# A two-layer hybrid decoder step: rows turned on TensorE, relu and square on ScalarE, first-layer weights cast DRAM to DRAM

### What is the reference?

```python
z = x @ w_in                       # 1024 x 2576, split among four mixers
y_a = a_b * conv3(a_c * a_h)       # short gated convolution
y_b = norm(gla(q, k, v, decay)) * g * silu(z_g)   # gated linear attention, state carried
y_c = silu(LN(conv31(c_a * sigmoid(c_g)) + b))    # Conformer convolution
y_d = u * (tril(Ws) @ LN(v) + b)   # gMLP, chunks of 128 tokens
x = LN(ALPHA * x + concat(y_a, y_b, y_c, y_d) @ w_out)
x = LN(ALPHA * x + relu(x @ w_ff1) ** 2 @ w_ff2)  # 1024 -> 4096 -> 1024
```

### Which lines change?

- Layer-2 input: the transposing DMAs go. The sync queue loads bf16 rows of `xb1` into a ring of three buffers `xst`; new mixer steps `xt` turn a chunk with eight TensorE transposes, and ScalarE copies the result to `xbM`. The first two chunks are turned late in the mixer of the block before, one after it has been filled further, the others at its end.
- Finished layer-1 rows are cast to bf16 by ScalarE into `castx` (in `xbF`), and the sync queue stores them to `xb1`; GpSimd's cast store goes.
- `f1`: ScalarE takes the relu in place in PSUM and then squares every tile; VectorE's share of the squares and the ring go. The PSUM bank comes free after the square.
- Weight tiles 5 to 22 of the first layer are cast DRAM to DRAM into `wc` by GpSimd's queue, one every third mixer step of block 0 from the first `lr` on, at most six under way, and block 0 loads them from there.
- With it: seven `acc` buffers instead of six; the last norm of a block (`ma`, `mb`) moves behind the first output projections of the next block; the loads of block 0's residual tiles and of the norm vectors move from the start into its mixer; the constants that place mixer steps among forward steps are set anew.

```diff
-NACC = 6
+NACC = 7
-M_FROM, M_TO = 0.042, 0.916
+M_FROM, M_TO = 0.1, 0.914
...
+    turned = [Step("M", "xt", b + 1, c, cost=8 * cols(128)) for c in range(chunks(b + 1))] if NSB <= b + 1 < NBLK else []
+    out += turned[:2]
     add("ot", npp - 1, cost=4 * cols(128))
     fill(len(todo))
+    out += turned[2:3]
...
-    return out
+    return out + turned[3:]
...
+            if b and (c, ch) in ((0, 1), (1, 0)):
+                out.append(Step("F", "mb" if c else "ma", b - 1, chunks(b - 1) - 1))
...
-    add("ma", nch - 1)
-    add("mb", nch - 1)
+    if b == NBLK - 1:
+        add("ma", nch - 1)
+        add("mb", nch - 1)
...
-M_LAG = {'on': 1950, 'sd': 868, 'ds': 2409, 'o': 101}
-F_LAG = {'f1': 289, 'xf': 2273, 'f2': 2265}
+M_LAG = {'on': 1591, 'sd': 758, 'ds': 1876, 'o': 2411, 'xt': 124, 'gt': 513, 'df': 843}
+F_LAG = {'f1': 299, 'xf': 695, 'f2': 2614}
...
+IMAGED = [5, 6] + list(range(7, 23))
+IMAGE_AT = [s for s in ORDER if s.b == 0 and s.stream == "M" and s.n >= 0 and s.ordinal and PLACE[("lr", 0, 0, 0, 0, 0)].n <= s.n][::3]
...
 # TensorE
+                if name == "xt":
+                    u = s.ordinal - 1
+                    pe.wait_ge(D["xst%d" % (u % 3)], 16 * (u // 3 + 1))
+                    bank_free(s)
+                    for fc in range(8):
+                        i = pe.transpose(psb(s).c(fc * 128, 128), xst[u % 3].c(fc * 128, 128), identb.c(0, 128))
+                    i.then_inc(S["pe_m"], 1)
...
 # ScalarE
+                if name == "xt":
+                    ready(s)
+                    act.activation(xbM.ap(s.i * 128, [[NTX, 8], [1, 128]]), psb(s).ap(0, [[128, 8], [1, 128]]), AF.Copy).then_inc(S["xt"], 1)
...
+                elif name == "mb" and l == 0:
+                    act.wait_ge(S["mb"], s.ordinal)
+                    act.activation(castx[s.i].c(0, 1024), acc_of(b, s.i).c(0, 1024), AF.Copy).then_inc(S["mc"], 1)
...
-                    act.activation(sring[u % 2].c(0, s.t), ps(s).c(0, s.t), AF.Relu).then_inc(S["f1"], 1)
-                    if s.j % 2 == 0:
-                        act.wait_ge(S["f1"], s.ordinal)
-                        act.activation(hbuf.c(s.j * NTX + s.k, s.t), sring[u % 2].c(0, s.t), AF.Square).then_inc(S["ha"], 1)
+                    act.activation(ps(s).c(0, s.t), ps(s).c(0, s.t), AF.Relu).then_inc(S["f1"], 1)
+                    act.wait_ge(S["f1"], s.ordinal)
+                    act.activation(hbuf.c(s.j * NTX + s.k, s.t), ps(s).c(0, s.t), AF.Square).then_inc(S["ha"], 1)
...
 # VectorE
-                elif name == "f1":
-                    if s.j % 2 == 1:
...
-                        dve.tensor_tensor(hbuf.c(s.j * NTX + s.k, s.t), sring[u % 2].c(0, s.t), sring[u % 2].c(0, s.t), ALU.mult).then_inc(S["hd"], 1)
...
 # GpSimd
-                elif name == "mb" and b < NSB:
...
-                    pool.dma_start(out=xchunk(xb1_d, b, s.i), in_=acc_of(b, s.i).c(0, 1024)).then_inc(D["accx%d" % (k % NACC)], 16)
...
+                if id(s) in IMAGE_AT:
+                    ti = IMAGE_AT[id(s)]
+                    i = IMAGED.index(ti)
+                    src, n = w_src(0, ti)
+                    pool.wait_ge(*pe_of(s))
+                    if i >= 6:
+                        pool.wait_ge(D["cz%d" % (i % 6)], 16 * (i // 6))
+                    pool.dma_start(out=dap(wc_d, ti * 128 * WCOLS, [[WCOLS, 128], [n, 8], [1, n]]), in_=src).then_inc(D["cz%d" % (i % 6)], 16)
...
 # SyncE
+                if w[0] < NSB and w[1] in IMAGED:
+                    i = IMAGED.index(w[1])
+                    sp.wait_ge(D["cz%d" % (i % 6)], 16 * (i // 6 + 1))
...
-                        sp.dma_start_transpose(out=xbM.ap(c * 128, [[NTX, 8], [1, 128]]), in_=xchunk(xb1_d, b - NSB, c)).then_inc(D["xt%d" % p], 16)
+                if b < NSB:
+                    sp.wait_ge(S["mc"], at("mb", b, c))
+                    sp.dma_start(out=xchunk(xb1_d, b, c), in_=castx[c].c(0, 1024)).then_inc(D["xb1s"], 16)
...
-            for c in range(MCH):
-                load_acc(0, c)
-            norms(0, 0)
-            norms(1, 0)
...
+                if b == 0 and name in ("g", "q") and s.j == 0:
+                    for c in range(3):
+                        if name == "g":
+                            load_acc(0, 3 * s.i + c)
+                    if name == "q":
+                        norms(s.i, 0)
```

More of the change, by code:

```diff
@@ L269, in forward_steps @@
                         add("mb", c - 1)
-    add("ma", nch - 1)
-    add("mb", nch - 1)
-    return out
-M_LAG = {'on': 1950, 'sd': 868, 'ds': 2409, 'o': 101}
-F_LAG = {'f1': 289, 'xf': 2273, 'f2': 2265}
+    if b == NBLK - 1:
+        add("ma", nch - 1)
+        add("mb", nch - 1)
+    return out
+M_LAG = {'on': 1591, 'sd': 758, 'ds': 1876, 'o': 2411, 'xt': 124, 'gt': 513, 'df': 843}
+F_LAG = {'f1': 299, 'xf': 695, 'f2': 2614}
 FREED = {
[1 row of a table removed]
[1 row of a table added]
     "lr": "lr", "gt": "gt", "v": "v", "g": "g", "ah": "ah", "ac": "ac", "q": "q", "k": "k", "ab": "ab", "c3": "c3",
     "kt": "kt", "sc": "sc", "ds": "ds", "o": "on", "ot": "ot", "sd": "sd",
[1 row of a table removed]
[1 row of a table added]
 }
 VECTOR_SIGNAL = {n: n for n in "da dn df dg wst cg cq cn gs v q k km ac c3 sc ds or on ot sq sd op la lb f2 f3 ma mb".split()}
-VECTOR_SIGNAL.update({"cv": "cb", "f1": "hd"})
-SCALAR_SIGNAL = {n: n for n in "dv du ca cv cs cl cy lr ge g ah ab kt xf".split()}
-SCALAR_SIGNAL.update({"cg": "cgt", "gt": "gl", "op": "oq", "f3": "fq", "lb": "lc"})
+VECTOR_SIGNAL.update({"cv": "cb"})
+SCALAR_SIGNAL = {n: n for n in "xt dv du ca cv cs cl cy lr ge g ah ab kt xf".split()}
+SCALAR_SIGNAL.update({"f1": "ha", "cg": "cgt", "gt": "gl", "op": "oq", "f3": "fq", "lb": "lc"})
 ADJACENT = ("df", "ds", "sd", "sq")
@@ L380, in ring_free @@
     return name, at(name, p.b, p.i, p.j)
[L384 to L391, removed]
 MSEQ = [(b, ti) for b in range(NBLK) for ti in (WD, WC, WV, WH, WB, 6) if not (b == 0 and WV <= ti <= WB)]
@@ L398, with cast_in @@
 NMR, NFR = 2, 3
+IMAGED = [5, 6] + list(range(7, 23))
+IMAGE_AT = [s for s in ORDER if s.b == 0 and s.stream == "M" and s.n >= 0 and s.ordinal and PLACE[("lr", 0, 0, 0, 0, 0)].n <= s.n][::3]
+IMAGE_AT = {id(s): IMAGED[i] for i, s in enumerate(IMAGE_AT[:len(IMAGED)])}
+assert len(IMAGE_AT) == len(IMAGED)
+def cast_in(w):
+    return w[0] == 0 and w[1] not in IMAGED
 def tile_name(s):
@@ L547, in build_program @@
         lng = [sb("lng%d" % i, 2048, F32) for i in range(2)]
+        castx = [Buf(xbF.t, xbF.pstride, 1024 * i, 1024) for i in range(MCH)]
         castb = [Buf(hbuf.t, hbuf.pstride, 1024 * i, 1024) for i in range(MCH)]
-        sring = [sb("sring%d" % i, TW, F32) for i in range(2)]
         diagA = sb("diagA", 6 * 128, BF16)
@@ L588, in build_program @@
         stas = sb("stas", 64, F32)
-        SCR = 28160
+        SCR = 27648
         scr_b = st.enter_context(nc.sbuf_tensor("scr", [128, SCR // 2], BF16))
@@ L608, in build_program @@
         r32 = [scr(R0 + 1536 * i, TW, F32) for i in range(4)]
-        wst = scr(R0 + 4096, 1024, F32)
+        xst = [scr(2048 * i, 1024, BF16) for i in range(3)]
         ssb = [scr(R0 + 2048 * i, 1024, BF16) for i in range(2)]
@@ L615, in build_program @@
         stcs = scr(C0, 960, F32)
+        wst = scr(C0, 1024, F32)
         csq = scr(C0 + 3072, 2 * TW, BF16)
@@ L625, in build_program @@
         on = [scr(C0 + 8192 + 1024 * i, 512, BF16) for i in range(2)]
-        reds = scr(C0 + 10240, 128, F32)
-        cst = scr(C0 + 9216, 316, F32)
+        reds = scr(C0 + 6144, 128, F32)
+        cst = scr(C0 + 6144, 316, F32)
         qs = [Buf(gCs.t, gCs.pstride, 512 * i, 512) for i in range(2)]
@@ L640, in psb @@
             return Buf(pst_b, 8192, 1024 * i, 1024)
-        names = ("dv da dp dn vt du df wst dg ca cgt cg cv cb cs cq cln cl cn cy lr gt gl gs ge v g q k km ah ac ab c3 "
-                 "kt sc ds os or opw on ot sq sdm sd op oq la lp lb lc xf f1 ha hd f2 f3 fq ma mp mb "
+        names = ("xt dv da dp dn vt du df wst dg ca cgt cg cv cb cs cq cln cl cn cy lr gt gl gs ge v g q k km ah ac ab c3 "
+                 "kt sc ds os or opw on ot sq sdm sd op oq la lp lb lc xf f1 ha f2 f3 fq ma mp mb mc "
                  "consts ngb pe_m pe_f pe_so dvc").split()
         S = {n: st.enter_context(nc.semaphore(n)) for n in names}
-        dnames = ("xin0 xin1 xins xt0 xt1 xt2 cM0 cM1 cF0 cF1 cF2 wM0 wM1 wF0 wF1 wF2 stM0 stM1 stF0 stF1 stF2 "
-                  "nx0 nx1 nx2 nx3 lng0 lng1 "
+        dnames = ("xin0 xin1 xins xst0 xst1 xst2 cM0 cM1 cF0 cF1 cF2 wM0 wM1 wF0 wF1 wF2 stM0 stM1 stF0 stF1 stF2 "
+                  "xb1s nx0 nx1 nx2 nx3 cz0 cz1 cz2 cz3 cz4 cz5 lng0 lng1 "
                   "ident cvec rmask hm4 bmk trilb sblkb tokm gw2 dlng dbias wstl stcl stal stgl "
                   "nvs nas nap ngp ngs ncp nco ncn").split()
-        dnames += ["%s%d" % (n, i) for n in ("accin", "accst", "accx") for i in range(NACC)]
+        dnames += ["%s%d" % (n, i) for n in ("accin", "accst") for i in range(NACC)]
```

(84 more changed lines are left out.)

### What did one profiled run look like?

The page is one execution under the profiler, slowest core; times in us unless marked ns, Lnnn a source line. Parts: engine busy times, 40 slices in busy tenths (PEclk is TensorE's granted clock), DMA queues, the critical chain, the costliest instruction groups (busy, mean ns, idle before and its releaser), DMA issues.

```text
span 1908.6 us, 34595 instructions; the slowest of 8 cores (1888.1 to 1908.6 us)
## 1 busy us (share of the span) xinstructions
PE 1636.1 (86%) x10698; PEld 980.9 (51%) x10698; DVE 917.8 (48%) x2029; ACT 677.5 (35%) x1474; POOL 142.0 (7%) x178
## 2 busy tenths in 40 slices
PE   2698899998699981837999988999987999887996
PEld 1354455553466640414676644555535666444664
DVE  1446532356732351728334576323577323676335
ACT  0142535322445220304353335353235452235323
POOL 1002000012100010111000010000001000000000
PEclk9798899999899995978999998999998999998998
DMA  9935465699439899494488483122382222233332
GB/s 193 217 95 78 124 164 100 146 197 247 167 96 141 162 126 156 82 206 133 105 165 179 129 226 112 67 89 70 109 246 91 93 89 87 83 102 142 133 117 94
DMA packets 122544, 255.66 MB, mean 134 GB/s; under 512 B 35408, under 2 KB 92768, under 8 KB 104160
## 3 DMA queue, kind: packets, MB, share of 16 engines
q1 hardware_dynamic: 64800, 196.24, 32.2%
q0 software_dynamic: 57568, 57.22, 23.4%
HBM read 253.53 MB, written 73.07 MB: 171 GB/s over the span
## 4 chain that ended last, share of the span: by engine, by line
PE 70%; DMA 10%; DVE 8%; issue 6%; SPq 4%; ACT 1%; another core or an unknown queue 1%; POOL 1%; DVEq 0%; POOLq 0%; ACTq 0%
PE pst L922 24%; PE pst L931 19%; PE pst L712 12%; PE pst L781 6%; SPq L1527 4%; DMA xb<-s_acc 4%; PE pst L723 2%; DVE s_acc L1104 2%; PE pst L907 2%; DMA s_xbM<-xpt 2%; DMA s_acc<-x 1%; DMA s_mr<-wc 1%; DMA s_acc<-xp 1%; DMA s_fr<-wc 1%
## 5 line engine op out<-in xcount | busy, mean ns | idle before, releaser
L922 PE MATMUL pst<-s_xbF,s_fr 128*128 128x384 bf16 (+2 forms) x3584 | 513.3, 298 | 50.8 <-DMA s_fr<-wc 37.7
L931 PE MATMUL pst<-s_fr,s_hbuf 128*128 128x512 bf16 x2176 | 490.0, 380 | 3.8 <-issue 3.4
L922 PEld LDWEIGHTS pst<-s_xbF,s_fr 128*128 128x128 bf16 x3584 | 328.3, 99 | 197.1 <-issue 62.3
L931 PEld LDWEIGHTS pst<-s_fr,s_hbuf 128*128 128x128 bf16 x2176 | 211.7, 98 | 241.8 <-issue 6.3
L1078 ACT ACTIVATE s_sring<-pst 128x384 f32<-128x384 f32 (+2 forms) x448 | 191.7, 428 | 344.1 <-PE pst L922 336.2
L712 PE MATMUL pst<-s_xbM,s_mr 128*128 128x384 bf16 (+4 forms) x1728 | 264.6, 301 | 49.9 <-DMA s_mr<-wc 19.4
L1404 DVE TENSOR_TENSOR s_hbuf<-s_sring 128x384 bf16<-128x384 f32 (+2 forms) x224 | 106.7, 482 | 311.2 <-ACT s_sring L1078 310.8
L712 PEld LDWEIGHTS pst<-s_xbM,s_mr 128*128 128x128 bf16 (+1 forms) x1728 | 160.7, 100 | 135.1 <-issue 62.4
L1412 DVE SCALAR_TENSOR_TENSOR s_acc<-s_acc,pst 128x512 f32<-128x512 f32 x204 | 140.2, 687 | 183.2 <-PE pst L931 183.1
L1064 ACT ACTIVATE pst<-s_acc 128x512 f32<-128x512 f32 x136 | 81.5, 599 | 230.8 <-DVE s_acc L1417 115.8
L907 PE MATMUL pst<-s_fr,s_ymix 128*128 128x512 bf16 x272 | 76.8, 434 | 74.9 <-ACT pst L1064 68.8
(11 more groups left out here) (150 smaller groups left out, 1346.1 us busy)
## 6 DMA issues: line engine op xcount, KB each, us to landing
s_fr<-wc SPq DMA_DIRECT2D x85, 1024.0 KB, 5.5
s_mr<-wc SPq DMA_DIRECT2D x25, 1024.0 KB, 6.1
wc<-s_fr SPq DMA_DIRECT2D x19, 1024.0 KB, 8.8
s_fr<-w_ff POOLq DMA_DIRECT2D x16, 1024.0 KB, 9.6
wc<-w_ff POOLq DMA_DIRECT2D x16, 1024.0 KB, 28.4
x<-s_acc SPq DMA_DIRECT2D x17, 512.0 KB, 14.1
s_acc<-x SPq DMA_DIRECT2D x17, 512.0 KB, 6.4
s_acc<-xp SPq DMA_DIRECT2D x16, 512.0 KB, 16.4
```

Source lines behind the costliest of these rows:

```text
L922: i = pe.matmul(ps(s).c(0, s.t), w.c(kc * 512 + (s.j % 4) * 128, 128), xbF.c(kc * NTX + s.k, s.t), start=kc == 0, stop=kc == 7)
L931: i = pe.matmul(ps(s).c(0, 512), hbuf.c(hc * NTX + s.k * 128, 128), w.c(hc * 512, 512), start=hc == 0, stop=hc == 7)
```

### How long did it take before?

| | |
|---|---|
| median of 3 runs | 1907.9 us (1904.75 to 1908.05) |
| profiled execution, its own time | 1910.11 us |
| span of the profile (slowest core) | 1908.6 us (cores 1888.1 to 1908.6) |
| busy: PE, DVE, ACT, POOL | 1636.1, 917.8, 677.5, 142.0 us |
| chain that ended last, by engine | PE 70%, DMA 10%, DVE 8%, issue 6%, sync queue 4% |
| granted TensorE clock, slowest core | 0.943 |
| DMA: sync queue, GpSimd's queue | 196.24 MB, 32.2%; 57.22 MB, 23.4% of 16 engines' span |

### What happened to the run time?

New time over old: 1.0378, so slower.

The change made the kernel slower: 1.0378 times the kernel before, 95% interval 1.0309 to 1.0447. It took 1971.0 and 1985.4 us, 1978 us in the mean, against a median of 1906.3 us for the kernel before beside them. The page itself shows the slowest core, at 2006.0 us and 0.907.

A forecast was written before the change was run, and what follows sets the result against it. TensorE was taken to bound the middle of every block, losing time at the start and at block handovers. Gains of 111 us less costs of 23 gave 88 us off 1907.9: 1820 us, range 1770 to 1878.

The forecast's parts named there:

- the eighteen DRAM casts crowd block 0: 7 us: In block 0, the eighteen weight-tile casts from DRAM to DRAM were to crowd it, a cost of 7 us.
- the way to a slower time: Block 0: casts fill GpSimd's queue, holding small powers some 90 us; ScalarE's squares cost 30 more; about 1940 us; slower 0.09.
- 30 us for ScalarE's squares: Part of the forecast's slower case: ScalarE's squares were to cost 30 us more, beside some 90 us in block 0.
- 36 of 37.7 us from the turn: TensorE's largest single wait, 37.7 us for a feed-forward weight tile behind transposing DMAs, was to shrink by 36 us.
- 45 of 71.1 us at the handovers: Output projection's waits behind ScalarE at the residual tile, 71.1 us, were to shrink by 45 us.
- 15 us at the start: At the start, 15 us off a 29.2 us first-weight-tile wait, as residual tiles and norm vectors no longer load there.
- 8 us for ScalarE's squares: In the last block, ScalarE's relu and square of every tile (892 ns against TensorE's 1.15 us) barely keeps up: 8 us cost.
- 15 us from the clock: A clock that falls less often was to gain some 15 us.
- 8 us for the turns: On TensorE, 17 turns of eight transposes at 0.46 us were to cost 8 us.

### Why was the prediction wrong?

**The main cause.** The forecast was 1820 us, faster; the change took 1978 us. Eighteen casts of weight tiles from DRAM to DRAM, issued within block 0's mixer, kept the DMA engines full or nearly so from about 80 to 305 us, and block 1's input, which goes through the same GpSimd queue, came to TensorE at 317.7 us. On core 2 TensorE lost 66.4 + 24.7 + 21.8 us to the norm's small powers, which GpSimd computes and which stood behind its waits for casts, and 27.7 us to that input: 140.6 us. With these casts alone undone the kernel took 1847 us, 0.9645 of the kernel before; with all eighteen kept, but twelve issued behind that input, it took 1849 to 1862 us.

**The step that failed** is "the eighteen DRAM casts crowd block 0: 7 us". The prediction put the crowding at 7 us without a working; it measured 131 to 140 us. The prediction had 28.4 us for one cast, from issue to landing, and never laid the eighteen on the time that they had. The trace before had the numbers: 57.22 MB on GpSimd's queue for 23.4% of the span is 446 us of all engines, 7.8 us a written MB; eighteen tiles, 18.9 MB, are some 147 us, put into a mixer that ended near 167 us and in which the DMA engines already had a share of 1.08 from 40 to 80 us and of 0.5 from 80 to 160. That is an estimate from shares that may include waiting for memory, and the true pace was slower: from 60 to 340 us of the changed kernel (core 2) GpSimd's queue wrote 20.59 MB, the eighteen tiles and 1.5 MB of input, in 68.4% of all engines' time, 9.3 us a MB, and the sync queue's transfers took another 19.3%. The first cast left at 67.7 us and the input behind the last was there at 317.7 us.

The mechanism stood in the prediction, as the way to a slower time: the casts "fill GpSimd's queue and its waits hold the mixer's small powers in block 0, some 90 us" (112.9 measured). A slower kernel had a chance of 0.09, and this way to it had only half of the cause: with GpSimd's waits taken away the kernel still took 1967 to 1988 us, since the waiting moved to the input, 122.2 us in one piece. The other part of that way, 30 us for ScalarE's squares, did not come at all. What stood behind the casts in the queue was not asked.

The Trainium skill, "DMA: Bandwidth & Descriptors", section "SWDGE vs HWDGE vs iDMA", says that a DMA that casts can only be issued by GpSimd, and that this path has one queue. By it the input, which casts too, could not pass the weight casts; the trace agrees, with 122.2 us of wait for an input that was issued after them. The same page, "Queues, rings and completion order", says that a DMA engine serves its queues in turn, packet by packet. The trace agrees so far that the sync queue was slowed by the casts but did not stand behind all of them: from 60 to 340 us (core 2) its four loads of forward ring tiles landed in 18.1 us in the median, the sixteen feed-forward casts in 69.6, and from 340 to 560 us, without casts, such a load took 4.8; the turns by packets no run here shows.

**The gains.** Without the casts' 7 us the forecast was a gain of 95 us; with the casts alone undone it was 3.5%, some 68 us. The terms follow one by one.

**36 of 37.7 us from the turn.** This was TensorE's one wait for a feed-forward tile, whose load stood on the sync queue behind transposing DMAs. The wait went, as forecast. Its net worth was about 18 us: with the casts undone and the transposing DMAs put back, that wait was 33.1 to 43.5 us on the eight cores, and the middle core's span was 18 us longer than with the casts alone undone. A wait that goes is worth less than its length where new waits and new work come in its place: here a median of 11.5 us of waits for the rows to be turned, and 7.7 us of turns.

**45 of 71.1 us at the handovers.** These are TensorE's waits in the output projection behind ScalarE's squares of the residual tile; a seventh residual buffer, a later last norm and a quicker store of the finished rows were to take 45 us of them. Nothing of it came: 65.5 us stayed, and with the casts undone they were 68.4 to 75.3 us on the eight cores, against 62.1 to 73.0 us before. On core 2 with the casts undone:

```profile
PE pst L923 <- ACT pst L1085: 50.9, 31, 13.5
...
PE pst L930 <- ACT pst L1085: 23.0, 5, 13.2
```

The longest wait fell from 24.8 to 13.5 us, but there are 36 of them instead of 20. A store of 49.63 us behind GpSimd's casts, which held the residual buffer, went as forecast, and another store took its place. The chain of the changed kernel at the handover from block 1 to block 2 in the forward part (core 2; start, us, what):

```profile
882.96 22.94 DMA x<-s_acc
...
908.11 18.36 DMA s_acc<-xp
```

The residual buffer must still be stored as float32 and loaded anew before the projection can add to it, and both run while the second layer's weights are being cast, with the DMA engines full (share 1.05 from 880 to 920 us). 22.94 + 18.36 us of store and load replaced 49.63 + 4.44 us, 13 us less on the chain there.

**15 us at the start.** With residual tiles and norm vectors loaded later, the wait of 29.2 us for the first weight tile was to shrink. Near in size, but by luck, for it was another wait: the first tile still came after 27.1 us of waiting, but a second wait of 13.6 us for a weight tile went. With the casts undone, the output projection of block 0 starts at 153.9 to 155.5 us on three cores, where it started at 163 to 167 before: some 10 us.

**8 us for ScalarE's squares.** ScalarE's relu and square of every tile were to hold TensorE a little in the last forward part. Nothing of it shows. The groups of these lines in the changed kernel, core 2 (busy us and mean ns of one, then idle time before):

```profile
L1102 ACT ACTIVATE s_hbuf<-pst 128x384 bf16<-128x384 f32 (+2 forms) x448 | 192.2, 429 | 42.2 <-ACT pst L1100 1.5
L1100 ACT ACTIVATE pst<-pst 128x384 f32<-128x384 f32 (+2 forms) x448 | 187.0, 417 | 283.6 <-PE pst L938 281.4 <-ACT s_hbuf L1102 0.3 <-issue 0.2
```

417 + 429 = 846 ns stay under TensorE's 1.15 us for a tile, both means over all widths. In the last forward part, where no mixer step lies between, ScalarE is busy for 2.05 of the 2.19 us between one group of three tiles (256, 256 and 128 columns) and the next. That is barely enough, as forecast, but it is enough: 24 tiles took TensorE 17.71 us in the changed kernel and in the kernel before:

```profile
1830.47 17.71 PE L938 MATMUL pst<-s_xbF,s_fr 128*128 128x256 bf16 x192
```

```profile
1823.35 17.71 PE L922 MATMUL pst<-s_xbF,s_fr 128*128 128x256 bf16 x192
```

**15 us from the clock, 8 us for the turns.** TensorE was busy for 1634.6 us before (median of the eight cores), for 1631.6 with the casts undone, and for 1623.9 with the casts undone and the transposing DMAs put back. So the 17 turns took 7.7 us, as forecast. The last of these kernels has the matmuls of the kernel before, at a mean granted clock of 0.952 to 0.964 on its cores instead of 0.939 to 0.945; that the clock gave back the 10.7 us between them is an estimate, as the cores of one run differ by up to 17 us.

**What the sum did not name.** Before, each core had 17.2 to 24.5 us of waits for mixer weight tiles loaded from `wc` and 7.0 to 13.4 us of waits behind ScalarE's line 979 (a gelu of the mixer). With the casts undone 0 to 2.2 us of the first are left and none of the second. Which part of the change took them away was not run alone.

**What stays open.** Whether the casts were slow for the DMA engines or for the memory that eight cores read at once was not separated; the DMA share may count both. Nor was the seventh buffer, the later last norm, the new placing of the mixer steps or ScalarE's squares run alone.

### What carries over to other kernels?

Before moving transfers to an earlier, "free" stage, add up their time at the pace that the trace shows for the same kind of DMA, and lay it on the length of that stage with what already runs there; a latency for one is not a price for eighteen. Then ask what the next stage needs through the same queue, and issue that first: the same eighteen casts cost 140 us ahead of the next block's input, and about 8 us with twelve of them behind it. A wait that an engine shows can be only the nearest form of a shortage: taking it away and finding the same end time, as here with GpSimd's waits, shows what lies behind.

### What did the runs show of the hardware?

Relu in place in PSUM and the square from PSUM were no slower than through a buffer in SBUF: 417 and 429 ns, against 428 and 464 ns before, for the same mix of widths.

While TensorE stood nearly idle, from 160 to 200 us of the changed kernel, its granted clock was 0.50 (1.2 of 2.4 GHz). After the wait for block 1's input the first 16 matmuls took 3.58 us of the chain, 16 of the same kind ten us later 1.75 us.

With GpSimd's waits for casts taken away, it stood 26.5 us between issuing the two halves of block 1's input, with nothing in the profile that released it. What held it, no run here tested.
